# The strict mask of a stick-breaking attention: matmuls of a mask tile, or GpSimd selections on the values

**Profile.** One profiled execution on the slowest core, in us unless ns is written; L12 is line 12 of the kernel. 1 busy time (PEld: TensorE's weight loads), 2 busy tenths in 40 slices (PEclk: granted clock), 3 DMA queues, 4 the chain that ended last, 5 costly groups with the idle time before them and its releaser, 6 DMA issues.

```text
span 872.2 us, 15053 instructions
## 1 busy us (share of the span) xinstructions
PE 858.6 (98%) x5824; PEld 754.7 (87%) x5824; DVE 677.0 (78%) x986; ACT 515.7 (59%) x750; POOL 50.8 (6%) x86
## 2 busy tenths in 40 slices
PE   8999999999999999999999999999999999999997
PEld 8999889888888889998898888888888778998885
DVE  5766459898887987566589888889878877699684
ACT  6655557765655774565486655656736757542552
POOL 3910000000000010000010000000100001000000
PEclk9999999999999999999999999999999999999999
DMA  8553325655546345324456465454353343462321
GB/s 297 206 174 141 137 105 188 223 182 208 189 165 220 145 169 198 141 98 145 146 205 241 145 221 205 152 203 183 104 211 145 104 144 130 180 223 91 124 97 49
DMA packets 21977, 144.64 MB, mean 166 GB/s; under 512 B 2831, under 2 KB 3103, under 8 KB 5280
## 3 DMA queue, kind: packets, MB, share of 16 engines
q1 hardware_dynamic: 20448, 139.47, 44.7%
q0 software_dynamic: 1328, 4.32, 1.5%
q10 hardware_dynamic: 144, 0.04, 0.0%
HBM read 142.78 MB, written 1.05 MB: 165 GB/s over the span
## 4 chain that ended last, share of the span: by engine, by line
PE 86%; DVE 7%; issue 2%; ACT 2%; DMA 1%; POOL 0%; SPq 0%; DVEq 0%; POOLq 0%; ACTq 0%
PE psC L1949 15%; PE psC L1860 11%; PE psC L1862 11%; PE psC L1861 11%; PE psC L1952 8%; PE psD L1860 5%; PE psD L1862 4%; PE psD L1861 4%; PE psC L1979 2%; PE psC L1981 2%; PE psC L1988 2%; DVE w_lo L1061 2%; PE psD L2234 1%; DVE arena L1258 1%; PE psD L2213 1%
## 5 line engine op out<-in xcount | busy, mean ns | idle before, releaser
L1061 DVE TENSOR_TENSOR w_lo<-raw,w_hi 128x2048 fp32r<-128x2048 f32 x125 | 285.7, 2287 | 57.3 <-ACT w_hi L528 56.7
L528 ACT ACTIVATE w_hi<-raw 128x2048 fp32r<-128x2048 f32 x125 | 238.6, 1913 | 68.3 <-PE psC L1862 40.7
L1949 PE MATMUL psC<-xT,w_hi 128*128 128x512 f32 x640 | 200.9, 395 | 0.0
L1952 PEld LDWEIGHTS psC<-xT,w_lo 128*128 128x128 f32 x640 | 120.2, 188 | 28.3
L1952 PE MATMUL psC<-xT,w_lo 128*128 128x256 f32 x640 | 125.7, 278 | 0.0
L1949 PEld LDWEIGHTS psC<-xT,w_hi 128*128 128x128 f32 x640 | 98.6, 189 | 1.2
L1860 PE MATMUL psC<-xT,w_hi 128*128 128x256 f32 x320 | 91.6, 286 | 0.0
L1861 PE MATMUL psC<-xT,w_hi 128*128 128x256 f32 x320 | 90.5, 283 | 0.0
L1862 PE MATMUL psC<-xT,w_lo 128*128 128x256 f32 x320 | 90.5, 283 | 0.0
L1860 PE MATMUL psD<-w_hi,oT_hi 128*128 128x512 f32 x208 | 81.4, 392 | 0.6 <-DVE oT_lo L1272 0.6
L1861 PE MATMUL psD<-w_lo,oT_hi 128*128 128x512 f32 x208 | 81.0, 390 | 0.0
(11 more groups left out here) (339 smaller groups left out, 1517.5 us busy)
## 6 DMA issues: line engine op xcount, KB each, us to landing
raw<-stream SPq DMA_DIRECT2D x130, 1024.0 KB, 4.8
gbc<-post_g POOLq DMA_DIRECT2D x6, 512.0 KB, 4.4
h<-x_in SPq DMA_DIRECT2D x2, 512.0 KB, 4.3
raw<-stream SPq DMA_DIRECT2D x4, 256.0 KB, 6.5
out<-h SPq DMA_DIRECT2D x3, 256.0 KB, 2.0
arena<-b_in POOLq DMA_DIRECT2D x1, 640.0 KB, 5.7
out<-h SPq DMA_DIRECT2D x2, 128.0 KB, 2.0
pv<-pvec POOLq DMA_DIRECT2D x1, 176.0 KB, 4.1
```

Source lines behind the costliest of these rows:

```text
L528: nc.scalar.activation(w_hi[:, slot, :], raw[:, raw_slot, :], ACT.Copy).then_inc(hi_done, 1)
L1061: V.tensor_tensor(w_lo[:, slot, :], raw[:, raw_slot, :], w_hi[:, slot, :].bitcast(F32), ALU.subtract).then_inc(lo_done, 1)
L1949: MM(psC[:, up_bank(e, a), :], hi[:, k, a * P:a * P + P], xT[:, kk_, :, :].rearrange("p i t -> p (i t)"), start=(kk_ == 0), stop=False, sk ...
L1952: ins = MM(psC[:, up_bank(e, a), 0:T], lo[:, k, a * P:a * P + P], xT[:, kk_, 0, :], start=False, stop=(kk_ == KT - 1), skip_group_check=True)
```

**Old kernel.**

- runs: 874.29, 873.52, 873.53 us; median 873.53 us
- profiled execution: 873.93 us, of which its span is 872.2 us
- TensorE matmuls: busy 858.6 us, 98% of the span
- VectorE: 677.0 us, 78%
- ScalarE: 515.7 us, 59%
- GpSimd: 50.8 us, 6%
- granted TensorE clock, mean: 0.998
- chain that ended last: TensorE 86%, VectorE 7%

**Reference program.**

```python
strict = jnp.arange(Q_BLOCK)[:, None] > jnp.arange(Q_BLOCK)[None, :]
...
    z = jnp.einsum('bhtd,bhsd->bhts', qb, kd)
    log_keep = jnp.where(strict, jax.nn.log_sigmoid(-z), 0.0)
    later = lax.cumsum(log_keep, axis=3, reverse=True) - log_keep
    attn = jnp.where(strict, jnp.exp(jax.nn.log_sigmoid(z) + later), 0.0)
    out = jnp.einsum('bhts,bhsd->bhtd', attn, vd)
```

**Patch.**

`mask_stick` and the matmuls of `mask_rows` go; the first logit matmul of a bank opens it. In place of them GpSimd clears the masked positions twice for every pair, each time with two affine selects of 128x(2x128) f32 in place: `clear_sums(p)` on `st_soft` behind VectorE's addition (semaphore `kept`), and `clear_probs(p)` on `st_prob` behind the exponential (semaphore `exp`). VectorE's `keep(p)` is cut in two: the addition, and `cut(p)`, which waits for `cleared` and makes the two parts; `cut(p)` stands directly behind `keep(p)`. TensorE's `outs_group` waits for `prob`, which the second selection now raises, and `logits` waits for `exp`. GpSimd's loop over groups stands behind its eight DMA issues and ahead of `post_scales(0)`.

```diff
--- before.py
+++ after.py
@@ -115,7 +115,6 @@
         neg_ones = sb("neg_ones", [P, P])
         neg_tri_r = sb("neg_tri_r", [P, P], F32R)
         neg_ones_r = sb("neg_ones_r", [P, P], F32R)
-        mask_stick = sb("mask_stick", [P, 384], BF16)
         mask_causal = sb("mask_causal", [P, 384], BF16)
         mask_window = sb("mask_window", [P, 384], BF16)
         mask_level = sb("mask_level", [P, 8, P], I8)
@@ -201,7 +200,7 @@
         xT_lo_done = sem("xT_lo_done")
         h_new = sem("h_new")
 
-        sz = {n: sem(f"stick_{n}") for n in ("logit", "ln", "split", "later", "prob", "out", "ohi", "olo")}
+        sz = {n: sem(f"stick_{n}") for n in ("logit", "ln", "kept", "cleared", "split", "later", "exp", "prob", "out", "ohi", "olo")}
 
         sm = [{n: sem(f"{s}_{n}") for n in ("logit", "max", "exp", "norm", "turned", "pT", "out", "gated", "ohi", "olo")}
               for s in ("fox", "win")]
@@ -419,12 +418,9 @@
 
             nc.gpsimd.memset(minus_half[:, :], -0.5).then_inc(pool_step, 1)
             nc.gpsimd.memset(ident_b[:, :], 0.0).then_inc(pool_step, 1)
-            nc.gpsimd.memset(mask_stick[:, :], 0.0).then_inc(pool_step, 1)
             nc.gpsimd.memset(neg_tri[:, :], -1.0).then_inc(pool_step, 1)
-            pool.wait_ge(pool_step, 5)
+            pool.wait_ge(pool_step, 4)
             keep(ident_b[:, :], ALU.not_equal, 1.0, 0, [[-1, P]], 1).then_inc(first_consts, 1)
-            for a in (0, 256):
-                keep(mask_stick[:, a:a + P], ALU.is_gt, NEG, 0, [[1, P]], -1).then_inc(first_consts, 1)
             keep(neg_tri[:, :], ALU.is_ge, 0.0, 0, [[-1, P]], 1).then_inc(first_consts, 1)
             pool.wait_ge(pre_mean, 1)
             nc.gpsimd.tensor_tensor(st[:, 0, 4, :], st[:, 0, 3, :], minus_half[:, :], ALU.pow).then_inc(row_scale, TT)
@@ -435,7 +431,7 @@
             nc.gpsimd.memset(mask_window[:, :], 0.0).then_inc(pool_step, 1)
             nc.gpsimd.memset(sel, 0.0).then_inc(pool_step, 1)
             nc.gpsimd.memset(mask_level[:, :, :], 0).then_inc(pool_step, 1)
-            done = 11
+            done = 10
             pool.wait_ge(pool_step, done)
             for li, m in enumerate(LEVELS):
                 half = level_view(mask_level[:, li + 1, :], m)[:, :, 1, :]
@@ -484,6 +480,25 @@
                 pool.wait_ge(pre_mean, i + 1)
                 nc.gpsimd.tensor_tensor(st[:, 2 * i, 4, :], st[:, 2 * i, 3, :], minus_half[:, :], ALU.pow).then_inc(row_scale, TT)
 
+            def clear_sums(p):
+
+                pool.wait_ge(sz["kept"], p + 1)
+                for a in (0, 2 * P):
+                    ins = keep(st_soft[p % 2][:, :, a:a + P], ALU.is_gt, 0.0, 0, [[0, 2], [1, P]], -1)
+                ins.then_inc(sz["cleared"], 1)
+
+            def clear_probs(p):
+
+                pool.wait_ge(sz["exp"], p + 1)
+                for a in (0, 2 * P):
+                    ins = keep(st_prob[p % 2][:, :, a:a + P], ALU.is_gt, 0.0, 0, [[0, 2], [1, P]], -1)
+                ins.then_inc(sz["prob"], 1)
+
+            for g in range(4):
+                clear_sums(2 * g)
+                clear_sums(2 * g + 1)
+                clear_probs(2 * g)
+                clear_probs(2 * g + 1)
             post_scales(0)
             for i in range(1, 4):
                 pre_scales(i)
@@ -743,7 +758,7 @@
                     act.wait_ge(s["later"], p + 1)
                     if p >= 2:
                         act.wait_ge(s["out"], p // 2)
-                    nc.scalar.activation(st_prob[p % 2], psD[:, 2 * (p % 2):2 * (p % 2) + 2, 0:384], ACT.Exp).then_inc(s["prob"], 1)
+                    nc.scalar.activation(st_prob[p % 2], psD[:, 2 * (p % 2):2 * (p % 2) + 2, 0:384], ACT.Exp).then_inc(s["exp"], 1)
 
                 def out_hi(g):
 
@@ -885,7 +900,7 @@
             pre_squares(0, 1)
             for q in range(4):
                 early_quarter(1, q)
-            act.wait_ge(first_consts, 4)
+            act.wait_ge(first_consts, 2)
             nc.scalar.activation(neg_tri_r[:, :], neg_tri[:, :], ACT.Copy).then_inc(consts_act, 1)
             act.wait_ge(ones_made, 1)
             nc.scalar.activation(neg_ones_r[:, :], neg_ones[:, :], ACT.Copy).then_inc(consts_act, 1)
@@ -1326,7 +1341,12 @@
 
                     dve.wait_ge(s["ln"], p + 1)
                     part = st_soft[p % 2]
-                    settle(V.scalar_tensor_tensor(part, psD[:, 2 * (p % 2):2 * (p % 2) + 2, 0:384], 0.0, part, ALU.max, ALU.add))
+                    V.scalar_tensor_tensor(part, psD[:, 2 * (p % 2):2 * (p % 2) + 2, 0:384], 0.0, part, ALU.max, ALU.add).then_inc(s["kept"], 1)
+
+                def cut(p):
+
+                    part = st_soft[p % 2]
+                    dve.wait_ge(s["cleared"], p + 1)
                     if p == 6:
                         dve.wait_ge(unit_done, u0 + 12)
                     elif 0 < p < 6:
@@ -1348,9 +1368,11 @@
                         out_lo(g - 1)
                     split_to(u0 + 3 * g + 5)
                     keep(2 * g)
+                    cut(2 * g)
                     if g < 3:
                         split_to(u0 + 3 * g + 6)
                     keep(2 * g + 1)
+                    cut(2 * g + 1)
                     if g < 3:
                         queries(g + 1)
                     split_to(u0 + 3 * g + 7)
@@ -2242,22 +2264,16 @@
                 def logit_banks(p):
                     return [psD[:, 2 * (p % 2) + r, :] for r in range(2)]
 
-                def mask_rows(g):
-
+                def logits(g):
+
+                    pe.wait_ge(chunk_freed_v, V_FREED[e0 + 3 * g + 1])
                     for p in (2 * g, 2 * g + 1):
                         if g:
-                            pe.wait_ge(s["prob"], p - 1)
-                        for z in logit_banks(p):
-                            MM(diagonal(z), ident_b[:, :], diagonal(mask_stick[:, :]), start=True, stop=False, skip_group_check=True)
-
-                def logits(g):
-
-                    pe.wait_ge(chunk_freed_v, V_FREED[e0 + 3 * g + 1])
-                    for p in (2 * g, 2 * g + 1):
+                            pe.wait_ge(s["exp"], p - 1)
                         zs = logit_banks(p)
                         for r, z in enumerate(zs):
                             rows = slice(DH * r, DH * r + DH)
-                            MM(z[:, 0:T], kT[rows, p, 0:P], qT[rows, p, :], start=False, stop=False, skip_group_check=True)
+                            MM(z[:, 0:T], kT[rows, p, 0:P], qT[rows, p, :], start=True, stop=False, skip_group_check=True)
                         for r, z in enumerate(zs):
                             rows = slice(DH * r, DH * r + DH)
                             ins = MM(z[:, T:384], kT[rows, p, P:T], qT[rows, p, P:T], start=False, stop=False, skip_group_check=True)
@@ -2306,12 +2322,11 @@
 
                 quartered(u0, e0, (xT_hi, xT_lo))
                 quartered(u0 + 1, e0 + 1, (xT_hi, xT_lo))
-                pe.wait_ge(first_consts, 4)
+                pe.wait_ge(first_consts, 2)
                 pe.wait_ge(consts_act, 2)
                 for at in range(8, 48):
                     if at % 12 == 10:
                         g = at // 12
-                        mask_rows(g)
                         if g:
                             outs_group(g - 1)
                         logits(g)
```

More of the change, by code:

```diff
@@ L2243, in logit_banks @@
                     return [psD[:, 2 * (p % 2) + r, :] for r in range(2)]
-                def mask_rows(g):
-                    for p in (2 * g, 2 * g + 1):
-                        if g:
-                            pe.wait_ge(s["prob"], p - 1)
-                        for z in logit_banks(p):
-                            MM(diagonal(z), ident_b[:, :], diagonal(mask_stick[:, :]), start=True, stop=False, skip_group_check=True)
                 def logits(g):
@@ L2256, in logits @@
                     for p in (2 * g, 2 * g + 1):
+                        if g:
+                            pe.wait_ge(s["exp"], p - 1)
                         zs = logit_banks(p)
```

**Estimate beforehand.** TensorE was taken as the bound, busy 98% of the span, with nothing absorbed in the first attention. Wait + 8.8, masks - 1.5, clock + 1.9 gave + 9.2 us: median 882.7 us, range 880.3 to 887.5 us.

**After the run.** Slower: a run takes 1.2% more time than it did.

| | before | changed |
|---|---|---|
| median (4 runs each) | 873.64 us | 884.94 us |
| lowest to highest | 873.52 to 874.29 | 884.21 to 885.00 |
| ratio | | 1.0124, 95% interval 1.0112 to 1.0135 |
| profiled execution, its span | 873.93, 872.2 us | 884.98, 883.3 us |

The change made the kernel 11.3 us slower. The forecast was 882.7 us, + 9.2 us, with 880.3 to 887.5 us as its range.

A forecast was written before the change was run, and what follows sets the result against it.

The forecast's parts named there:

- The wait at `later(0)`: First pair of the first attention: TensorE waits for GpSimd's queue and loses 8.8 us.
- 14 selections on `mask_level` end: GpSimd's queue ahead of pair 0: 14 x 0.215 us, ending at 34.6 us; median price 0.361 us as upper end.
- eight DMA issues: GpSimd's queue between the `mask_level` selections and pair 0's selections: 5.2 us, ending at 39.8 us.
- copy and subtraction: VectorE's `cut(0)` after GpSimd's selections for pair 0: 1.6 us, ending at 42.3 us.
- That the queue gets shorter once VectorE stands: GpSimd's selections speed up without VectorE's two-SBUF-operand subtractions beside them; otherwise the sum would be 7.1 us longer.
- The clock: TensorE restarts at half pace after the wait before `later(0)`: 1.9 us lost, ends 0 and twice that.
- Masks: Removed mask matmuls on TensorE: 0.5 us a group, 2.0 us for four groups, of which 1.5 us are won.
- No second wait: TensorE at `later(1)` to `later(7)`: added selections stay hidden, so no further wait.
- The slack of the sums: Groups 1 to 3: pair 3 has 2.4 us before its `later`; a pair's way gets 1.0 us longer.
- A: Rival: GpSimd's queue is not shortened, `clear_sums(0)` starts at 46.87 us; + 16.2, 889.7 us; chance 0.08.
- B: Rival: selections of this shape are slow, 2.0 us each, with waits in seven more pairs; some 898 us; chance 0.10.
- C: Rival: the wait before `later(0)` does not come about, only the masks' 2.0 us are won; 871.5 us; chance 0.02.

The follow-up runs named there:

- 1: Kernel before plus one wait: VectorE in pair 0 waits until GpSimd has issued its eight DMAs, masks still by matmul; 885.91 us, ratio 1.0133.
- 2: Changed kernel with only the eight DMA issues moved behind the selections of pairs 0 and 1; 880.08 us, ratio 1.0062.
- 3: Changed kernel with idle TensorE products added before the wait of `later(0)`: 70 products gave 885.40 us, 90 gave 882.88 us.
- 4: Changed kernel with VectorE's `w_lo` of unit 5 moved ahead of `cut(0)`, beside GpSimd's selections on `mask_level`; 887.28 us, ratio 1.0154.
- 6: Changed kernel, DMA issues behind the first power, constants in three gaps of first attention: 874.10 us; with `sel` waiting for rotary angles, 872.62 us.
- 8: Order of 6 with selection passes doubled (first version): 876.83 us; with the wait for the angles, doubled 874.51 us, four times 894.56 us.

**Why the prediction was right, point by point.**

**The wait at `later(0)`** is the loss, and it comes from GpSimd's queue: shown by 1 (the wait alone) and 2 (5.2 us of queue taken away). It was sized at 8.8 us and is 10.6 us; of the 2.2 us by which the median missed the forecast this is 1.9. The sum's steps against the timeline:

| step | forecast | measured |
|---|---|---|
| second selection on 128x2048 ends | 31.4 us | 32.05 us |
| 14 selections on `mask_level` end | 34.6 | 36.6 |
| eight DMA issues | 5.2 long | 5.2 |
| selections of pair 0 | 0.8 long | 0.78 |
| copy and subtraction | 1.6 long | 1.55 |
| `later(0)` starts | 42.35 | 44.25 |

The mis-sized term is the 14 selections: 0.215 us each, from four behind a long one, where they took 4.57 / 14 = 0.33 us. They are two rounds of seven, and the changed kernel's trace shows that those of a round differ: 0.66, 0.47, 0.37, 0.31, 0.27, 0.25 and 0.25 us. The four of the earlier trace rows were the last four of a round, the cheapest. Their median in the trace of before, 0.361 us, which I named as the upper end, was the better price.

Another 0.6 us is the start of the queue. Half of it is there at the power, which starts at 16.95 us, before at 16.63; the other half comes at the first selection on `mask_level`, at 22.91 us, which took 1.72 us, before 1.42. It runs beside a `w_lo` of VectorE that starts at 22.18 us, before at 21.56, because ScalarE rounded that weight unit, for whose load it had waited, from 20.24 us, before from 19.61. The kernels of experiments 2, 3 and 4 are the changed one up to there, and in their traces this starts anywhere from 18.77 to 20.29 us. So I take the 0.6 us for a difference between executions; no run shows its cause.

**That the queue gets shorter once VectorE stands** was right in sign and size: without it the last DMA issue would have ended at 46.87 us; it ended at 41.83. Experiment 4 put one subtraction back and got 1.9 us back. Here "SBUF — State Buffer" of the Trainium skill, section "Who interferes with whom", and the runs agree.

**The clock** was sized from the pace at the kernel's start at 1.9 us, and measured at 1.86 us in the trace and at 1.75 to 2.2 us by removing it (3). That the size was right is partly luck: waits of 5 and of 2 us cost 2.7 and 3.0 us.

**Masks**: 1.5 us forecast for three groups, 1.37 measured; with all four won (6), 1.6 us.

**No second wait** before `later(1)` to `later(7)`: right. The slack of the sums was right (8). What the prediction did not look at was the selections on the probabilities of the last pairs; with single passes they are hidden, at two passes they are the first to show.

**The rivals.** A (queue not shortened) is refuted by the changed kernel's own trace, where the first selection starts at 41.83 us and not at 46.87; 4 shows why. B (slow selections): 128x(2x128) took 0.39 us each in pair 0, where 0.40 was computed. C (no wait) needs another order of GpSimd's queue. That order exists (6), and then the masks' gain does come: 872.62 us.

**What to carry to other kernels.**

Before work is handed to an engine that is "6% busy", look when those 6% are: here they lay in front of the first new instruction. It was due at 29.66 us and stood behind constants and DMA issues until 41.83 us, and that became 10.6 us of TensorE's time. Price such a queue as it will be after the change, since what slowed it (VectorE) may now be waiting for it. And when constants are moved away, look at what they then run beside: long selections of GpSimd held small operations of VectorE beside the MLP and beside the rotary angles, and only behind the angles were they free.

**What the runs showed of the hardware that was not expected.**

A shorter idle time of TensorE did not cost less at the lower clock. Idle for 10.2, 9.1, 4.9 and 2.0 us (changed kernel, experiments 1, 2 and 3 with 70 products), it needed 1.86, 1.8, 2.7 and 3.0 us more from `later(0)` to `later(1)`. In the first two the clock fell well inside the wait and part of the low stretch was spent idle; in the last it fell at the end of the wait, and the low stretch, from 43.5 us at the latest to 50 us, was nearly all work. The Trainium skill says in "TensorE: Matmul & The Clock Gate", section "HAM oscillation — how this bites in real kernels", that the rule is to have no long idle gaps; here an idle time of 2.0 us, behind 8 us of products of 128 columns, was enough. The idle time alone does not decide it, though. With every pass made twice (8, first version) TensorE stood for 2.58 us before the logits of group 2, and the clock stayed at 1.00:

```profile
72.77 0.70 PE L2294 MATMUL psD<-qT,kT 64*128 64x256 f32 x4 [2.58 <-DVE kT L1356]
```

```profile
60.00:120.00 60.00, 56.08 (x417) 50.98 (x416) 40.55 (x46) 31.16 (x32) 28.90 (x58) 1.00 0.38 140
```

With four passes three waits of 1.8 us each stood before the outputs. Behind those that ended at 50.22 and at 105.84 us the clock stayed at 1.00; behind this one it was at 0.50 from 78 us, with TensorE at work again, to 82 us:

```profile
77.46 0.66 PE L2321 MATMUL psC<-arena,vt 128*64 128x256 f32 x4 [1.84 <-POOL arena L417]
```

What else decides, no run here tells apart. A wait of some 2 us may cost its own length and no more, or 2 to 3 us on top.
